# Up projection by seven products of quadrants per pair of column blocks, with weight sums formed by DMA

## Chip, cores and metric

The kernel runs on one core of one Trainium2 chip. The metric is the time of one execution in microseconds, measured on the device.

## What is computed

One decoder layer over 512 tokens of width 1024 in float32: two attention mixers with an output projection, and an MLP. The change concerns only the MLP at the end:

```
h  = rms_norm(x2, ln2_g)                      # 512 x 1024
a  = relu(h @ w_up) ** 2                      # w_up 1024 x 4096
y  = x2 + a @ w_down                          # w_down 4096 x 1024
```

## The kernel before

TensorE (PE) multiplies in a 32-bit format that keeps part of the mantissa, so each factor is held as a high and a low half: ScalarE (ACT) copies a tile into its high half, VectorE (DVE) subtracts that from the tile to get the low half, and each product takes three matmuls (high by high, high by low, low by high). For weights these are `split_hi` and `split_lo`; a tile ("piece") of 128 x 1024 weights, 512 KB, passes through `raw`, which has 3 slots, into the halves `w_hi` and `w_lo`, which have 5 (`RING`).

SyncE (SP) loads the pieces in the order of `PIECES`, piece `n` into slot `n % 3`. It waits in order: for each piece until the low half of the piece three before is done (`raw_free`). All its transfers go through one queue (q1). GpSimd (POOL) has another (q0).

The up projection computes the transpose, one block of 128 columns of `w_up` at a time, 32 blocks; each is 8 chunks of 128 inputs by three matmuls over all 512 tokens. The first 4 blocks (`STARTED`) are done in parts among the last steps of the output projection; the other 28 follow one another in banks S and O, ACT takes each from its bank with a Relu, DVE squares it in place in `a_all`. Nothing else is asked of DVE and ACT there than this and the split of one piece per block.

The down projection multiplies `a` by `w_down` in 8 steps of 4 blocks. Each step is a 2 x 2 by 2 x 2 product of quadrants done with seven products `m1` to `m7` (256 tokens by 256 inputs by 512 outputs), 56 jobs in the order of `JOBS`: first `m2`, `m5`, `m1` of all steps, then `m3`, `m4`, `m6`, `m7` of all steps. Per job DVE forms the difference of two quadrants of `a` where the product needs one (`factor_of`: five of the seven products), the low half of the factor and of the weight (`job_lo`); ACT forms the high halves (`job_hi`). PE may be up to 8 factors behind (`S_RING`). At the end of a product DVE adds its bank to `x` (`product_in`) before the bank is used by the next product.

The four sums of weight quadrants that `m3`, `m4`, `m6`, `m7` need are formed by DMA in DRAM: SP copies one quadrant to `down_sums` (32 copies of 512 KB, one behind each raw load from `COPY_FROM` on), and POOL, once the copies of a group of 8 have landed, adds the other onto it with an accumulating DMA (`add_sum`, 32 of them, two in flight). The sums are then loaded as raw pieces.

```
            for k in range(len(SUM_JOBS)):
                add_sum(k)
```

Of the kernel before, what the change touches and what calls it, by code (L numbers as in the profile page):

```python
# [60 lines left out]

STEPS = N_UP // 4
# [3 lines left out]
FACTOR = {"m1": ((0, 0), (1, 1)), "m2": ((1, 1), (1, 0)), "m5": ((0, 1), (0, 0)), "m3": ((0, 0), None),  # L66
          "m4": ((1, 1), None), "m6": ((1, 0), (0, 0)), "m7": ((0, 1), (1, 1))}
DIFFS = [job for job in JOBS if FACTOR[job[0]][1]]
SUMS = {"m3": (1, 3), "m4": (2, 0), "m6": (0, 1), "m7": (2, 3)}
SUM_JOBS = JOBS[3 * STEPS:]  # L70
MORE, S_RING, S_TMP = 4, 8, 3
FIRST_UP = N_UP - RING

def weight_pieces():
# [17 lines left out]
    add("up", N_UP, 1024)  # L92
# [12 lines left out]
N_WEIGHTS = PIECE_AT["quad", (0, 0)]  # L105
COPY_FROM = PIECE_AT["cmp", 0]
# [60 lines left out]
STARTED = 4  # L167
# [31 lines left out]
DENSE += [("up", f) for f in range(N_UP)]  # L199


def last_user(piece):

    what, i, _, _ = PIECES[piece]
    if what in ("uq", "ukv"):
        return (what, NT - 1, 1)
    if what == "wo":
        return ("wo", i // 4, WO_LAST[i // 4], i // 2 % 2)
    if what == "up":
        return (what, i)  # L210
    return (what, NT - 1)
# [97 lines left out]
def build(nc, a, out, known):  # L309
    with ExitStack() as ctx:  # L310
# [101 lines left out]
        s_hi = place("s_hi", S_RING * 512, F32R, at=r_down).rearrange("p (b j s) -> p b j s", b=S_RING, j=2)  # L412
        s_lo = place("s_lo", S_RING * 512, F32R, at=r_down + S_RING * 2048).rearrange("p (b j s) -> p b j s", b=S_RING, j=2)
        s_tmp = place("s_tmp", S_TMP * 512, at=r_down + S_RING * 4096).rearrange("p (b j s) -> p b j s", b=S_TMP, j=2)
        w_diff = place("w_diff", 1024, at=r_down + S_RING * 4096 + S_TMP * 2048)
# [10 lines left out]

        def job_halves(d):

            if d >= RING + MORE:
                return job_halves(d - RING - MORE)  # L430
            if d < RING:
                return halves_of(PIECE_AT["up", FIRST_UP + d])
            cols = slice(2 * (d - RING), 2 * (d - RING) + 2)
            return [h[:, cols, :].rearrange("p k s -> p (k s)") for h in (act_hi, act_lo)]

        def quadrant(of, i):
            rows, k = of
            return a_all[:, 4 * i + 2 * k:4 * i + 2 * k + 2, 2 * P * rows:2 * P * rows + 2 * P]

        def factor(d):  # L440

            m, i = JOBS[d]
            one, other = FACTOR[m]
            return s_tmp[:, DIFFS.index((m, i)) % S_TMP, :, :] if other else quadrant(one, i)

# [42 lines left out]
        sum_copied, sum_added = [signal(f"sum_copied{b}", 16) for b in range(4)], [signal(f"sum_added{b}", 16) for b in range(2)]  # L488

# [16 lines left out]
        part_in, factor_diff, job_used = signal("part_in"), signal("factor_diff"), signal("job_used")  # L506
        y_done = signal("y_done")
# [5 lines left out]
        sums_dram = nc.dram_tensor("down_sums", [len(SUM_JOBS), P, 1024], F32, kind="Internal").ap()  # L513

# [20 lines left out]
        def used_by(n):  # L535
# [3 lines left out]
            if what == "up":  # L539
# [1707 lines left out]
```

## Time and profile before

| | |
|---|---|
| median of 3 runs | 663.47 us (663.19 to 663.6) |
| the profiled execution | 663.92 us |
| its span, first to last instruction | 662.1 us |
| busy: PE | 648.5 us, 98% |
| busy: DVE | 444.7 us, 67% |
| busy: ACT | 338.2 us, 51% |
| busy: POOL | 113.3 us, 17% |
| granted PE clock, mean | 0.997 |
| DMA q1 (SP): share of the 16 engines | 36.0% |
| DMA q0 (POOL): share of the 16 engines | 15.3% |

The profile is one execution. Its rows give the start and length of each instruction, groups of them by line, what an idle engine waited for, and the packets of the DMA queues. A matmul's shown length is longer than the step from one to the next, since they overlap: what a matmul costs is read from the distance between starts. The page's slices of the span show PE at 9 or more tenths in nearly all of them, and DMA at 9 and more between the 22nd and 29th of 40.

### The profile page before, as it was taken

The numbers are of one execution on the slowest core, as the hardware profiler recorded it, in microseconds if no ns is written. First come the engines' busy times: TensorE is split into PE (matmuls) and PEld (weight loads), VectorE is DVE, ScalarE is ACT, GpSimd is POOL, SyncE is SP. The second block draws the span as 40 slices with busy tenths as digits, with TensorE's granted clock in tenths as the row PEclk, the third lists the DMA queues.
The fourth block names the chain that finished last, engine by engine and source line by source line (L and its number), as shares of the span: only waits on it lengthen the run. The fifth ranks groups of instructions, "written<-read, shape, count | busy, mean of one in ns | idle before, by whom it ended". The sixth has DMA issues, their size and how long they took to land.

```text
span 662.1 us, 10368 instructions
## 1 busy us (share of the span) xinstructions
PE 648.5 (98%) x3685; PEld 551.4 (83%) x3685; DVE 444.7 (67%) x827; ACT 338.2 (51%) x696; POOL 113.3 (17%) x169
## 2 busy tenths in 40 slices
PE   8999999999999999999999999999999999799998
PEld 5999888887789888888998888888888888588886
DVE  5666656589887879888524333333378999988855
ACT  6554675567896647574422222222245556665530
POOL 2426655222320101010111112111000000000000
PEclk9999999999999999999999999999999999899999
DMA  8341307260409215220499999999412444676623
GB/s 288 122 163 36 128 32 231 95 254 1 128 14 361 73 64 192 100 93 1 147 249 310 324 256 223 219 219 234 138 63 72 133 133 147 188 222 200 195 80 127
DMA packets 26469, 103.60 MB, mean 156 GB/s; under 512 B 3464, under 2 KB 3848, under 8 KB 25906
## 3 DMA queue, kind: packets, MB, share of 16 engines
q1 hardware_dynamic: 20610, 82.68, 36.0%
q0 software_dynamic: 5664, 20.20, 15.3%
q8 instruction: 30, 0.49, 0.3%
q14 instruction: 21, 0.17, 0.1%
q10 hardware_dynamic: 144, 0.07, 0.0%
HBM read 100.78 MB, written 35.70 MB: 206 GB/s over the span
## 4 chain that ended last, share of the span: by engine, by line
PE 80%; DVE 12%; issue 3%; ACT 3%; DMA 2%; SPq 0%; DVEq 0%; ACTq 0%
PE bank L1715 11%; PE bank L1717 11%; PE bank L1716 11%; PE bank L2064 9%; PE bank L2062 9%; PE bank L2063 9%; PE bank L1735 7%; PE bank L1967 3%; DVE s_lo L1629 2%; PE bank L1910 2%; PE bank L1949 2%; DVE w_lo L1633 2%; DVE act_lo L1633 2%; PE bank L1921 1%; PE bank L1922 1%
## 5 line engine op out<-in xcount | busy, mean ns | idle before, releaser
L2062 PE MATMUL bank<-act_hi,w_hi 128*128 128x512 f32 (+3 forms) x280 | 103.9, 371 | 0.0
L2064 PE MATMUL bank<-act_hi,w_lo 128*128 128x512 f32 (+3 forms) x280 | 103.6, 370 | 0.0
L2063 PE MATMUL bank<-act_lo,w_hi 128*128 128x512 f32 (+3 forms) x280 | 103.6, 370 | 0.0
L1715 PE MATMUL bank<-w_hi,act_hi 128*128 128x512 f32 (+3 forms) x224 | 89.2, 398 | 1.5 <-DVE w_lo L1154 0.6
L1656 DVE TENSOR_TENSOR a_all<-a_all 128x512 f32<-128x512 f32 x32 | 22.2, 692 | 93.6 <-ACT a_all L1134 93.6
L1717 PE MATMUL bank<-w_hi,act_lo 128*128 128x512 f32 (+3 forms) x224 | 79.7, 356 | 0.0
L1716 PE MATMUL bank<-w_lo,act_hi 128*128 128x512 f32 (+3 forms) x224 | 79.7, 356 | 0.0
L1134 ACT ACTIVATE a_all<-bank 128x512 f32<-128x512 f32 x32 | 19.1, 598 | 116.1 <-PE bank L2064 116.1
L1154 DVE TENSOR_TENSOR w_lo<-raw,w_hi 128x1024 fp32r<-128x1024 f32 (+3 forms) x56 | 63.6, 1143 | 11.0 <-ACT w_hi L820 11.0
L956 ACT ACTIVATE p_buf<-s_buf,stats 128x128 f32<-128x128 f32 (+3 forms) x96 | 53.7, 560 | 32.9 <-PE bank L1735 18.1
L2063 PEld LDWEIGHTS bank<-act_lo,w_hi 128*128 128x128 f32 x280 | 52.7, 188 | 8.8
L2064 PEld LDWEIGHTS bank<-act_hi,w_lo 128*128 128x128 f32 x280 | 52.7, 188 | 8.7
L2062 PEld LDWEIGHTS bank<-act_hi,w_hi 128*128 128x128 f32 x280 | 52.7, 188 | 8.7
L820 ACT ACTIVATE w_hi<-raw 128x1024 fp32r<-128x1024 f32 (+3 forms) x56 | 54.2, 979 | 7.4 <-PE bank L1717 4.1
L1715 PE MATMUL bank<-w_hi,s_hi 128*128 128x512 f32 (+1 forms) x130 | 50.2, 386 | 0.0
L1717 PE MATMUL bank<-w_hi,s_lo 128*128 128x512 f32 (+1 forms) x130 | 50.1, 386 | 0.0
L1716 PE MATMUL bank<-w_lo,s_hi 128*128 128x512 f32 (+1 forms) x130 | 50.1, 386 | 0.0
L1715 PEld LDWEIGHTS bank<-w_hi,act_hi 128*128 128x128 f32 x224 | 42.1, 188 | 9.5 <-issue 2.6
L1716 PEld LDWEIGHTS bank<-w_lo,act_hi 128*128 128x128 f32 x224 | 42.3, 189 | 5.9 <-issue 1.2
L1717 PEld LDWEIGHTS bank<-w_hi,act_lo 128*128 128x128 f32 x224 | 42.1, 188 | 5.4
L1735 PE MATMUL bank<-consts,p_buf 128*128 128x128 f32 x248 | 45.0, 279 | 1.2 <-ACT p_buf L956 0.5
L797 POOL DMA_DIRECT2D down_sums<-w_down x32 | 26.1, 827 | 109.4 <-DMA down_sums<-w_down 109.4
(260 smaller groups left out, 1404.6 us busy)
## 6 DMA issues: line engine op xcount, KB each, us to landing
raw<-weights SPq DMA_DIRECT2D x54, 512.0 KB, 5.5
down_sums<-w_down SPq DMA_DIRECT2D x32, 512.0 KB, 6.3
down_sums<-w_down POOLq DMA_DIRECT2D x32, 512.0 KB, 8.2
raw<-down_sums SPq DMA_DIRECT2D x32, 512.0 KB, 3.5
raw<-w_down SPq DMA_DIRECT2D x16, 512.0 KB, 3.4
x<-x SPq DMA_DIRECT2D x8, 512.0 KB, 6.8
raw<-weights SPq DMA_DIRECT2D x7, 384.0 KB, 4.3
bias<-bias_by_distance POOLq DMA_DIRECT2D x1, 2048.0 KB, 9.1
```

The costliest lines, as they stand in the source:

```text
L797: pool.dma_start(sums_dram[k], a["w_down"][SUMS[m][1], step], accum_op=ALU.add, max_dma_last_dim=4096).then_inc(*sum_added[k % 2].mark(k))
L820: ins = act.activation(hi[:, 0:width], raw[:, n % RAW, 0:width], ACT.Copy)
L956: act.activation(p_buf[:, n % 2, 0:nk], s_buf[:, n % 2, 0:nk], ACT.Exp, scale=-1.0, bias=neg_max[:, m:m + 1], accum_out=den[:, d:d + 1]).t ...
L1154: ins = dve.tensor_tensor(lo[:, 0:width], raw[:, n % RAW, 0:width], hi[:, 0:width].bitcast(F32), ALU.subtract)
L1633: dve.tensor_tensor(lo, src, hi.bitcast(F32), ALU.subtract).then_inc(*lo_done.mark(JOBS[d]))
L1715: pe.matmul(dst, a_h, w_h, start=start, stop=False, skip_group_check=onto)
L1716: pe.matmul(dst, a_h, w_l, start=False, stop=False, skip_group_check=onto)
L1717: return pe.matmul(dst, a_l, w_h, start=False, stop=stop, skip_group_check=onto)
L1735: ins = pe.transpose(bank[0:m, i * step:i * step + k], tile, ident[0:k, 0:k])
L2062: pe.matmul(dst, h[:, ws], act_hi[:, k, cols], start=k == 0, stop=False)
L2063: pe.matmul(dst, h[:, ws], act_lo[:, k, cols], start=False, stop=False)
L2064: ins = pe.matmul(dst, l[:, ws], act_hi[:, k, cols], start=False, stop=k == KD - 1)
```

## The change

**Up projection.** Blocks 4 to 31 are taken in 14 pairs (`PAIRS`). A pair is a 2 x 2 (two blocks, two halves of the 1024 inputs) by 2 x 2 (two halves of the inputs, early and late 256 tokens) product of quadrants, done with seven products of 256 columns (`pair_product`: 4 chunks by three matmuls). It has three weight pieces: `P` with two quadrants as they are, `A` and `B` with sums of two quadrants. A seventh factor `d`, a difference of the two quadrants of `P`, is formed by DVE in place in `raw` (`diff_of`), and split into halves of its own (`diff_hi`, `diff_lo`). So the raw slot of a `P` piece is free only after `diff_lo`. PE's order within pair p: `A`, `D`, then `P` of pair p+1, then `B` of pair p (in the last pair the first job of the down projection stands in the place of `P`).

**Sums of `w_up`.** They are formed as those of `w_down`: 28 copies by SP to `up_sums` (two behind each of the first eight pieces from `cmp` on, then one behind each), and 28 accumulating DMAs by POOL in 7 batches of 4 (`add_up`): batches 0 to 3 among POOL's small steps of the attention phase, batch 4 after the first up block, batches 5 and 6 after `A` of pairs 0 and 1. The 32 copies for `w_down` move behind the pieces from `P` of pair 0 to `A` of pair 10, one each; its 32 adds wait for `A` of pair 3 and on, three for each pair.

**The tokens' side.** The five sums and differences G1, G3, G4, G6, G7 of quadrants of `h` are formed from the transposed rows (`factor_sum`, 11 operations by DVE with the second use of G4, `factor_hi_of` 10 by ACT, `factor_low` 10 by DVE), around the first four up blocks; for tokens 256 to 511 ACT keeps a copy of the transposed rows (4 copies).

**Out of the banks.** For each pair ACT copies the `A` bank (`keep`), DVE adds it to the `P` bank (`cross_out`), adds the `D` bank to the kept copy (`first_out`, two operations), and adds that to the `B` bank (`diagonal_out`); ACT then does Relu and Square, two passes for each half of the pair. `B` accumulates onto the bank that `P` opened.

**Down projection.** `m3` joins the first group of products (`m2`, `m5`, `m3`, `m1`), so its sums are loaded there. Per step DVE forms two differences of quadrants in place in `a_all` when the step's blocks are done (`row_diffs`), and three of the seven products need a difference of their own instead of five. `product_in` is called four or six jobs after a product's last job instead of eight.

The diff, cut to its core:

```diff
-JOBS = [(m, i) for i in range(STEPS) for m in ("m2", "m5", "m1")]
-JOBS += [(m, i) for i in range(STEPS) for m in (("m3", "m4", "m6", "m7") if i else ("m3", "m6", "m7", "m4"))]
+GROUP_A, GROUP_B = ("m2", "m5", "m3", "m1"), ("m4", "m6", "m7")
+JOBS = [(m, i) for i in range(STEPS) for m in (GROUP_A if i < STEPS - 1 else ("m2", "m5", "m1", "m3"))]
+JOBS += [(m, i) for i in range(STEPS) for m in (GROUP_B if i else ("m6", "m4", "m7"))]
...
+SUM_JOBS = [job for job in JOBS if job[0] == "m3"] + JOBS[4 * STEPS:]
...
+    add("up", STARTED, 1024)
+    add("P", 1, 1024)
+    for p in range(PAIRS):
+        add("A", p + 1, 1024, first=p)
+        if p + 1 < PAIRS:
+            add("P", p + 2, 1024, first=p + 1)
+        add("B", p + 1, 1024, first=p)
     for i in range(STEPS):
         out.extend(("quad", (q, i), 1024, False) for q in (0, 3))
-    out.extend(("sum", job, 1024, False) for job in JOBS[3 * STEPS:])
+        out.append(("sum", ("m3", i), 1024, False))
+    out.extend(("sum", job, 1024, False) for job in JOBS[4 * STEPS:])
...
+COPIES = {}
+for _k in range(2 * PAIRS + len(SUM_JOBS)):
+    _at = _k // 2 if _k < 16 else _k - 8
+    COPIES.setdefault(PIECE_AT["cmp", 0] + _at, []).append(("up", _k) if _k < 2 * PAIRS else ("down", _k - 2 * PAIRS))
...
             what, i, _, split = PIECES[n]
+            if what == "P":
+                return lo_done.at(("d", i))
...
+            x_, z_ = (D, S)[p % 2]
+            return x_, z_, T[p % 2][:, 0:2 * P]
...
+                elif what in ("A", "B"):
+                    k = 2 * i + int(what == "B")
+                    sp.wait_ge(*up_added[k // BATCH].at(BATCH * (k // BATCH) + BATCH - 1))
+                    source = up_sums[k]
+                else:
+                    source = a["w_pairs"][i, 0] if what == "P" else a["w_down"][i[0], i[1]] if what == "quad" else a["weights"][n, :, 0:width]
...
+                for kind, k in COPIES.get(n, ()):
+                    if kind == "up":
+                        sp.dma_start(up_sums[k], a["w_pairs"][k // 2, 0]).then_inc(*up_copied[k // BATCH].mark(k))
+                    else:
+                        m, step = SUM_JOBS[k]
+                        sp.dma_start(sums_dram[k], a["w_down"][SUMS[m][0], step]).then_inc(*sum_copied[k // 8].mark(k))
...
+            def add_up(b):
+                pool.wait_ge(*up_copied[b].at(BATCH * b + BATCH - 1))
+                for k in range(BATCH * b, BATCH * b + BATCH):
+                    pool.dma_start(up_sums[k], a["w_pairs"][k // 2, 1 + k % 2], accum_op=ALU.add,
+                                   max_dma_last_dim=4096).then_inc(*up_added[b].mark(k))
...
                 m, step = SUM_JOBS[k]
+                pool.wait_ge(*dense_done.at(("A", 3 + k // 3)))
                 pool.wait_ge(*sum_copied[k // 8].at(8 * (k // 8) + 7))
                 if k >= 2:
                     pool.wait_ge(*sum_added[k % 2].at(k - 2))
                 pool.dma_start(sums_dram[k], a["w_down"][SUMS[m][1], step], accum_op=ALU.add,
                                max_dma_last_dim=4096).then_inc(*sum_added[k % 2].mark(k))
...
+            for b in range(4, len(up_added)):
+                pool.wait_ge(*dense_done.at(("up", 0) if b == 4 else ("A", b - 5)))
+                add_up(b)
...
+                    if t >= 2:
+                        act.wait_ge(*turned.at(("ln2", t, half)))
+                        act.activation(kept_rows(t, half), TD[bank_of("T", ("ln2", t, half))].rearrange("p (k s) -> p k s", k=4), ACT.Copy)
...
+            def diff_hi(p):
+                act.wait_ge(*weight_diff.at(p))
+                if p >= 2:
+                    act.wait_ge(*dense_done.at(("D", p - 2)))
+                n = PIECE_AT["P", p]
+                act.activation(d_halves[p % 2][0], raw[:, n % RAW, 0:512], ACT.Copy).then_inc(*hi_done.mark(("d", p)))
+            def squared(key, tile, scale):
+                act.activation(tile, tile, ACT.Relu, scale=scale).then_inc(*pair_relu.mark(key))
+                act.wait_ge(*pair_relu.at(key))
+                act.activation(tile, tile, ACT.Square).then_inc(*sq_done.mark(key))
+            def keep(p):
+                if p >= 2:
+                    act.wait_ge(*pair_out.at(("diagonal", p - 2)))
+                act.wait_ge(*dense_done.at(("A", p)))
+                act.activation(pair_sum(p), pair_banks(p)[1].rearrange("p (h s) -> p h s", h=2), ACT.Copy).then_inc(*pair_kept.mark(p))
+            def cross_square(p):
+                act.wait_ge(*pair_out.at(("cross", p)))
+                squared(("cross", p), cross(p), 1.0)
+            def diagonal_square(p):
+                act.wait_ge(*pair_out.at(("diagonal", p)))
+                squared(("diagonal", p), diagonal(p), -1.0)
             ln_his(1, [0])
             to_hi(("mix", 1, 0), act_hi[:, 4:8, 0:P], 4, P)
...
+            for p in range(PAIRS):
+                if p + 2 < PAIRS:
+                    split_hi(PIECE_AT["P", p + 2])
+                if p == PAIRS - 1:
+                    job_hi(0)
+                if p:
+                    diagonal_square(p - 1)
+                keep(p)
+                cross_square(p)
+                if p + 2 < PAIRS:
+                    diff_hi(p + 2)
+                if p + 1 < PAIRS:
+                    split_hi(PIECE_AT["B", p + 1])
+                if p + 2 < PAIRS:
+                    split_hi(PIECE_AT["A", p + 2])
+            job_hi(1)
+            job_hi(2)
+            diagonal_square(PAIRS - 1)
+            for d in range(3, len(JOBS)):
                 job_hi(d)
...
+            def diff_of(p):
+                n = PIECE_AT["P", p]
+                piece_ = raw[:, n % RAW, :]
+                dve.wait_ge(*lo_done.at(n))
+                dve.tensor_tensor(piece_[:, 0:512], piece_[:, 0:512], piece_[:, 512:1024], ALU.subtract).then_inc(*weight_diff.mark(p))
+            def diff_lo(p):
+                n = PIECE_AT["P", p]
+                hi, lo = d_halves[p % 2]
+                dve.wait_ge(*hi_done.at(("d", p)))
+                dve.tensor_tensor(lo, raw[:, n % RAW, 0:512], hi.bitcast(F32), ALU.subtract).then_inc(*lo_done.mark(("d", p)))
...
+            def cross_out(p):
+                x_, _, _ = pair_banks(p)
+                dve.wait_ge(*pair_kept.at(p))
+                dve.tensor_tensor(cross(p), halves(x_)[:, ::-1, :], pair_sum(p), ALU.add).then_inc(*pair_out.mark(("cross", p)))
+            def first_out(p):
+                w_ = pair_banks(p)[2]
+                z = pair_sum(p)
+                dve.wait_ge(*dense_done.at(("D", p)))
+                dve.wait_ge(*pair_out.at(("cross", p)))
+                dve.tensor_tensor(z[:, 0, :], z[:, 0, :], w_, ALU.subtract)
+                dve.tensor_tensor(z[:, 1, :], z[:, 1, :], w_, ALU.add).then_inc(*pair_out.mark(("first", p)))
+            def diagonal_out(p):
+                x_, _, _ = pair_banks(p)
+                dve.wait_ge(*dense_done.at(("B", p)))
+                dve.wait_ge(*pair_out.at(("first", p)))
+                dve.tensor_tensor(diagonal(p), halves(x_), pair_sum(p), ALU.add).then_inc(*pair_out.mark(("diagonal", p)))
+            def row_diffs(i):
+                dve.wait_ge(*sq_done.at(("diagonal", 2 * i - 1) if i else STARTED - 1))
+                dve.tensor_tensor(quadrant((0, 1), i), quadrant((0, 0), i), quadrant((0, 1), i), ALU.subtract)
+                dve.tensor_tensor(quadrant((1, 0), i), quadrant((1, 0), i), quadrant((1, 1), i), ALU.subtract).then_inc(*uv_done.mark(i))
             ln_lows(1, "ln2", [0])
             mix_lows(1, 0)
...
+                if p:
+                    diagonal_out(p - 1)
+                if p + 2 < PAIRS:
+                    split_lo(PIECE_AT["P", p + 2])
+                if p == 0:
+                    factor_low("G6", 1)
+                    factor_low("G6", 0)
+                if p == PAIRS - 1:
+                    job_lo(0)
+                cross_out(p)
+                if p + 2 < PAIRS:
+                    diff_of(p + 2)
+                first_out(p)
+                if p + 2 < PAIRS:
+                    diff_lo(p + 2)
+                if p + 1 < PAIRS:
+                    split_lo(PIECE_AT["B", p + 1])
+                if p + 2 < PAIRS:
+                    split_lo(PIECE_AT["A", p + 2])
+                if p == 1:
+                    row_diffs(0)
+                if p and p % 2 == 0:
+                    row_diffs(p // 2)
+                if p == PAIRS - 2:
+                    factor_of("m1", 0)
+                    factor_of("m2", 0)
+            factor_of("m5", 0)
+            job_lo(1)
+            diagonal_out(PAIRS - 1)
+            row_diffs(STEPS - 1)
+            factor_of("m1", 1)
...
+                at = d - 4
+                if at == JOB_AT["m2", STEPS - 1]:
                     for t in range(2):
...
+            def pair_product(dst, w, g, start=True, onto=False):
+                g_h, g_l = rows_factor(g)
...
+                for k in range(KD // 2):
+                    pe.matmul(dst, h[:, k * P:(k + 1) * P], g_h[:, k, :], start=start and k == 0, stop=False, skip_group_check=onto)
+                    pe.matmul(dst, h[:, k * P:(k + 1) * P], g_l[:, k, :], start=False, stop=False, skip_group_check=onto)
+                    ins = pe.matmul(dst, l[:, k * P:(k + 1) * P], g_h[:, k, :], start=False, stop=k == KD // 2 - 1, skip_group_check=onto)
+                return ins
...
+            def own_products(p):
...
+                elif p == 1:
+                    pe.wait_ge(*relu_done.at(1))
+                else:
+                    pe.wait_ge(*pair_out.at(("diagonal", p - 2)))
+                h, l = piece("P", p)
+                pair_product(x_[:, 0:2 * P], (h[:, 512:1024], l[:, 512:1024]), "G4")
+                pair_product(x_[:, 2 * P:4 * P], (h[:, 0:512], l[:, 0:512]), "G3", start=False, onto=True).then_inc(*dense_done.mark(("P", p)))
...
+            def sum_products(p):
...
+                    pe.wait_ge(*pair_out.at(("first", p - 2)))
+                h, l = piece("A", p)
+                pair_product(z_[:, 0:2 * P], (h[:, 0:512], l[:, 0:512]), "B22")
...
+                    pe.wait_ge(*g_sum.at(("G6", 0)))
+                pe.wait_ge(*lo_done.at(("d", p)))
+                pair_product(w_, d_halves[p % 2], "G1").then_inc(*dense_done.mark(("D", p)))
...
+            def last_products(p):
...
+                pe.wait_ge(*pair_out.at(("cross", p)))
+                h, l = piece("B", p)
+                pair_product(x_[:, 2 * P:4 * P], (h[:, 0:512], l[:, 0:512]), "G6", start=False, onto=True)
+                pair_product(x_[:, 0:2 * P], (h[:, 512:1024], l[:, 512:1024]), "G7", start=False, onto=True).then_inc(*dense_done.mark(("B", p)))
...
+            own_products(0)
+            for p in range(PAIRS):
+                sum_products(p)
+                if p + 1 < PAIRS:
+                    own_products(p + 1)
+                else:
+                    job(0)
+                last_products(p)
+            for d in range(1, len(JOBS)):
                 job(d)
```

## Rows read from the trace of the kernel before

**Rows 1.** Busy time by stage: us, then busy (count) by engine, PE clock, DMA share, GB/s.

```profile
350.00:375.00 25.00, 25.00 (x112) 20.71 (x111) 8.90 (x9) 6.18 (x8) 4.05 (x5) 1.00 1.05 315
376.00:460.00 84.00, 84.00 (x372) 69.58 (x371) 30.56 (x32) 24.47 (x32) 16.25 (x20) 1.00 0.99 233
```

**Rows 2.** Timeline of PE, blocks of 256 and of 512 columns: start us, us, engine, line.

```profile
313.08 0.28 PE L2062 MATMUL bank<-act_hi,w_hi 128*128 128x256 f32 x1
...
314.40 0.28 PE L2064 MATMUL bank<-act_hi,w_lo 128*128 128x256 f32 x1
...
350.37 0.39 PE L2062 MATMUL bank<-act_hi,w_hi 128*128 128x512 f32 x1
...
352.64 0.39 PE L2063 MATMUL bank<-act_lo,w_hi 128*128 128x512 f32 x1
```

**Rows 3.** Timeline of PE in the down projection, where `m6` begins.

```profile
575.87 0.62 PE L1715 MATMUL bank<-act_hi,s_hi 128*128 128x512 f32 x1 [4.33 <-DVE x L1652]
...
579.27 0.48 PE L1717 MATMUL bank<-act_hi,s_lo 128*128 128x512 f32 x1
```

**Rows 4.** Busy time of the two us behind that wait, columns as in rows 1.

```profile
576.00:578.00 2.00, 2.00 (x6) 1.52 (x7) 2.00 (x4) 0.18 (x1) 0.00 (x0) 0.51 0.58 203
```

**Rows 5.** DVE groups by shape, 420 to 662 us: busy us, mean ns.

```profile
L1633 DVE TENSOR_TENSOR w_lo<-raw,w_hi 128x1024 fp32r<-128x1024 f32 x29 | 35.4, 1221 | 4.3 <-ACT w_hi L1129 4.3
L1629 DVE TENSOR_TENSOR s_lo<-s_tmp,s_hi 128x512 fp32r<-128x512 f32 x40 | 27.4, 685 | 3.4 <-ACT s_hi L1120 3.3
...
L1652 DVE TENSOR_TENSOR x<-x,bank 128x512 f32<-128x512 f32 x19 | 12.2, 683 | 11.0 <-PE bank L1717 10.7
```

**Rows 6.** ACT groups by shape, 420 to 662 us.

```profile
L1129 ACT ACTIVATE w_hi<-raw 128x1024 fp32r<-128x1024 f32 x29 | 30.5, 1050 | 6.5 <-DMA raw<-down_sums 6.4
L1120 ACT ACTIVATE s_hi<-s_tmp 128x512 fp32r<-128x512 f32 x40 | 25.2, 630 | 31.0 <-DVE s_tmp L1643 18.1 <-PE bank L1717 12.9
...
L1134 ACT ACTIVATE a_all<-bank 128x512 f32<-128x512 f32 x15 | 9.0, 598 | 54.8 <-PE bank L2064 54.8
```

**Rows 7.** Timeline of ACT, Relu of the fourth up block.

```profile
348.45 0.60 ACT L1134 ACTIVATE a_all<-bank 128x512 f32<-128x512 f32 x1 [1.14 <-PE bank L2064]
```

**Rows 8.** Timeline of DVE, last low halves of the normalised rows.

```profile
333.80 1.29 DVE L1168 TENSOR_TENSOR act_lo<-bank,act_hi 128x512 fp32r<-128x512 f32 x2 [4.38 <-ACT act_hi L833]
341.04 0.69 DVE L1656 TENSOR_TENSOR a_all<-a_all 128x512 f32<-128x512 f32 x1 [5.95 <-ACT a_all L1134]
```

**Rows 9.** Timeline of SP, raw loads in the up projection.

```profile
356.81 0.33 SPq L625 DMA_DIRECT2D raw<-weights  x1
...
362.25 0.33 SPq L625 DMA_DIRECT2D raw<-weights  x1
```

**Rows 10.** DMA, 350 to 375 us: packets, MB, share; issues, KB each, us to landing.

```profile
q1 hardware_dynamic: 881, 5.25, 52.4%
q0 software_dynamic: 700, 2.61, 52.2%
...
down_sums<-w_down POOLq DMA_DIRECT2D x5, 512.0 KB, 9.3
raw<-weights SPq DMA_DIRECT2D x5, 512.0 KB, 11.7
down_sums<-w_down SPq DMA_DIRECT2D x5, 512.0 KB, 13.1
```

**Rows 11.** DMA, 376 to 460 us, no copies left.

```profile
q1 hardware_dynamic: 2335, 9.00, 29.8%
...
down_sums<-w_down POOLq DMA_DIRECT2D x20, 512.0 KB, 7.8
raw<-weights SPq DMA_DIRECT2D x15, 512.0 KB, 6.7
```

**Rows 12.** DMA, 470 to 545 us, neither copies nor adds.

```profile
raw<-w_down SPq DMA_DIRECT2D x15, 512.0 KB, 3.4
```

**Rows 13.** Timeline of POOL at the start of the sparse attention.

```profile
173.22 0.53 POOL L746 MEMSET v_diag<- 128x512 f32 x1 [13.39 <-PE bank L1910]
```

**Rows 14.** The page's group of the accumulating DMAs on POOL.

```profile
L797 POOL DMA_DIRECT2D down_sums<-w_down x32 | 26.1, 827 | 109.4 <-DMA down_sums<-w_down 109.4
```

More of the change, by code:

```diff
@@ L198 @@
 DENSE += [("wo", *job) for job in WO_JOBS]
-DENSE += [("up", f) for f in range(N_UP)]
+DENSE += [("up", f) for f in range(STARTED)]
 def last_user(piece):
@@ L1613, in _, with weight_difference @@
             after(("wo", 1, 0, 1))
+            diff_of(0)
+            for g in ("G4", "G1", "G7"):
+                factor_low(g, 1)
+            diff_lo(0)
             ln_lows(0, "ln2")
+            factor_sum("G3", 1)
+            for g in ("G4", "G1", "G7"):
+                factor_sum(g, 0)
+            factor_low("G3", 1)
+            factor_low("G4", 0)
+            factor_sum("G3", 0)
+            factor_low("G1", 0)
+            factor_low("G7", 0)
+            factor_low("G3", 0)
+            factor_sum("G6", 0)
+            after(("up", 1))
+            diff_of(1)
+            after(("up", 2))
+            diff_lo(1)
+            after(("up", 3))
+            def weight_difference(i):
+                for q in (0, 3):
+                    n = PIECE_AT["quad", (q, i)]
+                    dve.wait_ge(*raw_in[n % RAW].at(n))
+                if i:
+                    dve.wait_ge(*lo_done.at(("m1", i - 1)))
+                else:
+                    dve.wait_ge(*dense_done.at(("D", PAIRS - 2)))
+                n = PIECE_AT["quad", (0, i)]
+                dve.tensor_tensor(w_diff, quads(raw[:, n % RAW, :]), quads(raw[:, (n + 1) % RAW, :]), ALU.subtract).then_inc(*dve_step.mark(("w_diff", i)))
             def job_lo(d):
@@ L1620, in job_lo @@
                 if m == "m5":
[L1621 to L1627 removed]
+                    weight_difference(i)
@@ L1684, in _ @@
             for t in range(2):
-                product_in("m6", t, 2 + t, 1, ALU.add, "m3", last=True)
+                product_in("m6", t, 2 + t, 1, ALU.subtract, "m3", last=True)
             product_in("m7", 0, 0, 0, ALU.add, "m4", last=True)
@@ L2154, in job @@
                         pe.wait_ge(*part_in.at(("m3", 2, 1)))
-                        for lo, bank in ((0, dst), (256, O[0])):
+                        for lo, bank in ((0, dst), (1, O[0])):
                             for j in range(2):
-                                ws = slice(512 * j + lo, 512 * j + lo + 256)
-                                ins = three(bank[:, 0:256], (s_hi[:, d % S_RING, j, rows], s_lo[:, d % S_RING, j, rows]), 256,
-                                            (h[:, ws], l[:, ws]), bool(lo) and j == 0, j == 1, not lo)
+                                ins = three(bank[:, 0:256], (s_h[:, j, rows], s_l[:, j, rows]), 256,
+                                            (h[:, 2 * j + lo, :], l[:, 2 * j + lo, :]), bool(lo) and j == 0, j == 1, not lo)
                             ins.then_inc(*mixed.mark((m, t) if lo else "last half"))
```

278 lines of the change are left out of this document (183 added, 95 removed).

## Prediction

> **What bounds the kernel now.** I read the busy times by stage first. In the up projection PE is busy for the whole of every stage while DVE and ACT work a third of the time, and the DMA engines are full [rows 1]: the stage goes at PE's pace, and its transfers are late without anyone waiting. Then PE's timeline, for the price of a matmul: 11 steps of 256 columns take 1.32 us, 0.120 each; 10 steps of 512 take 2.27 us, 0.227 each [rows 2]. The 28 blocks are 28 x 24 x 0.227 = 152.5 us, the 56 jobs after them 56 x 12 x 0.227 = 152.5 us. They begin at 348.4 [rows 7]; 348.4 + 305.0 is 653.4, and the span ends at 662.1. Of the 8.7 us between, 4.33 are one wait for DVE where `m6` takes the bank of `m2` [rows 3]; behind it the clock granted is 0.51, so 1.2 GHz instead of 2.4 [rows 4], and 8 steps take 3.40 us instead of 1.82. That place costs 5.9 us; the rest is the last product's way out. Last I read the DMA queues, because the change adds much there.
>
> **PE's part.** A pair takes 7 x 12 = 84 matmuls of 256 columns, 84 x 0.120 = 10.08 us, where two blocks took 48 x 0.227 = 10.9. For 14 pairs 141.1 us against 152.5: 11.4 us less, if nothing makes PE wait. The count of jobs in the down projection stays 56.
>
> **DVE and ACT per pair.** DVE: three low halves of 1024 columns at 1.22; `diagonal_out`, `cross_out`, `diff_of`, `diff_lo` at 0.685; `first_out` twice at no more than that; two `row_diffs` for every second pair [rows 5]. That is 3.66 + 2.74 + at most 1.37 + 0.69 = 8.5 us. ACT: three high halves at 1.05, `keep` at 0.60, four passes and `diff_hi` at 0.63 [rows 6]: 6.9 us. Both fit in 10.08, so neither is the bound by its total.
>
> **The loop through one raw slot.** What matters is an order. Slot by slot, `P` of pair p+4 can be loaded only when `diff_lo(p+3)` is done, and that stands at the end of a chain that begins with the landing of `P` of p+3: `split_hi` 1.05, the two passes for the pair before 1.26 and `keep` 0.60, all three queued on ACT in that order; `cross_out` 0.685 on DVE; two passes 1.26 and `diff_hi` 0.63 on ACT; `diff_lo` 0.685 on DVE. That is 6.2 us [rows 5, 6], then the load. One turn per pair: a pair cannot take less than 6.2 us plus the time L from issue to landing. `cross_out` also releases `B` on PE, so PE waits with the loop. L is 3.4 us when nothing else moves [rows 12]: 9.6 us, under PE's 10.08. With two adds in flight it is 6.7 [rows 11]: 12.9 us. Behind copies, with adds, it is 11.7 [rows 10]. The old order had no such loop: its raw pieces were taken every 5.44 us [rows 9] and five halves deep.
>
> **What the DMA engines are asked.** During the pairs SP issues three loads a pair and, up to `A` of pair 10, three copies of the down sums with them; POOL issues 12 adds of `up_sums` by pair 1 and from pair 3 on three adds a pair. The old trace has that very mix: from 350 to 375 us, five loads, five copies, five adds in 25 us with the engines full, the queues sharing them 52.4 to 52.2 [rows 10]. One of each per 5.0 us, so three of each per 15.0 us. The upper end is q1 by itself: there two transfers were issued every 5.44 us [rows 9] and the loads were still 11.7 us behind, so 2.72 us a transfer beside adds, 6 x 2.72 = 16.3 us. The lower end, if adds pause now and then, is 13.5. I take 15.3 for pairs 1 to 9, whose `P` load queues behind copies, and 12.9 for pairs 10 and 11. Pairs 12 and 13 wait for no `P` load: 10.1 and, with a job of 2.7 in the place of `P`, 9.9.
>
> **Start of the pairs.** The factors of the tokens' side give DVE 21 operations of 0.685 around 316 to 348 us and ACT 14 of about 0.6. DVE sits idle 4.38 us before its last low halves and 5.95 us after them [rows 8], and the first four blocks run on PE meanwhile, so I cost them at nothing; without that cover the worst is that `G3` is late by some 3 us. But `P` of pair 2 can load only after `diff_lo(1)`, near 350; it lands at 354 to 356, and ACT takes it before `keep(0)`. Splitting it (1.05 + 1.22), two low halves of G6 (1.37) and `cross_out` end near 360, while PE could begin `B` of pair 0 at 358.4. Wait 1 to 3 us: pair 0, with its own `P` and that of pair 1 in front, takes 12.96 + 2.0 = 15.0.
>
> **Earlier stages.** The first 16 copies go two behind a piece; loads there come early enough (the pieces from `cmp` to `w1` are split long after they land), so nothing. POOL's first four adds are issued where it idles 13.39 us [rows 13], at 0.83 each [rows 14]; `bias_ct`, `gain_ln2` queue behind them on q0 and are needed later. Four copies on ACT in `ln_his`, 0.60 each: 0 to 2.4 us; I take 0, as ACT is not what PE waits for there.
>
> **Into and through the down projection.** The third job (`m3`) stands on DVE behind `diagonal_out(13)`, which needs `B` of pair 13, then `row_diffs(7)`, which needs ACT's two passes: 0.685 + 1.26 + 1.37 + 0.685 + 1.9 = 5.9 us after `B`, while PE has one job, 2.7: a wait of 3.2 us (0 if DVE's overlaps help, hardly more). In the first group DVE then needs 4 x 1.9 + 1.22 + 3 x 0.685 = 10.9 us per four jobs, PE 10.9: level. Where `m6` begins, `product_in` of `m2` now stands four jobs after its last instead of eight and DVE has two differences less per step, so the 5.9 us go: three jobs (8.2 us) lie between, DVE needs 1.4 + 1.9.
>
> **Sum.** Pairs: 15.0 + 9 x 15.3 + 2 x 12.9 + 10.1 + 9.9 = 198.5, less the job of 2.7 in it, 195.8 against 152.5: +43.3. Then -5.9 and +3.2: +40.6. The profiled execution took 663.92 us (span 662.1 and 1.8 around it), 0.45 above the median, less than the 0.2% (1.3 us) that a measurement can tell. 663.9 + 40.6 = 704.5; I say 704. Its own range, from 13.5 and 16.3 us a pair and the two waits: 686 to 716.
>
> PE will wait about 5 us in each of these pairs, as long as the wait after which the clock fell [rows 3, 4]. I give that no price: from `cross_out` over `B` and the next `A` to the next `cross_out` PE's part of a pair is 7.0 us, and 12.8 with every matmul at 1.2 GHz, still less than 15.3.
>
> **Rivals.**
> - *The transfers stay hidden* (other side): q1 gets its loads through as if alone, L is 3.4 us, the loop 9.6, and PE sets the pace. 141.1 + 1.5 instead of 152.5, then -5.9 and +3.2: 651. For it: loads are small in share without copies [rows 11]. Against it: the engines are full already [rows 1]. It decides below L = 3.9 us (10.08 - 6.2). Chance 0.17.
> - *Only the single load's wait counts*: SP's copies drain between loads, and each pair pays L = 6.7. 15.0 + 11 x 12.9 + 20.0 - 2.7 = 174.2, +21.7 - 2.7: 683. For it: the loop leaves q1 idle stretches. Against: six transfers a pair. Chance 0.13.
> - *A transfer beside adds always costs its time twice*: without copies q1 used 29.8% of 84 us for 9.00 MB, 17.2 pieces [rows 11], so 1.46 us of engine time each. Six of them doubled are 17.5 us a pair with copies; a single load lands after 2 x 1.46 and the 1.94 that 3.4 us [rows 12] leave over, 4.9, so 11.0 a pair. 15.0 + 9 x 17.5 + 2 x 11.0 + 20.0 - 2.7 = 211.8, +59.3 - 2.7: 720. For it: the even shares of rows 10. Against it: ten transfers and five adds did pass in 25 us there, where this price makes 29 for the transfers, and a single load took 6.7, not 4.9. Chance 0.06. The Trainium skill has this as a rule ("DMA: Bandwidth & Descriptors", Queues, rings and completion order: each DMA engine goes round its queues, one packet from each); the even shares agree with it, the 6.7 us do not, and where they differ the sum above goes by the rows.
> - *Gain and loss cancel* near 664: 0.03.
>
> **How the numbers follow.** The forecast has 0.61. Range 660 to 722: it leaves out the first rival and little else. Faster 0.18, same 0.03, slower 0.79.
>
> **What would show it.** Right: pairs 15 to 16 us apart up to pair 9, about 13 after; PE idle before each `B` for DVE's `cross_out`, ACT idle before `split_hi` of a `P` piece for its DMA; loads of `up` landing in 8 to 12 us; no wait at `m6`. Wrong: `P` loads landing in under 4 us, pairs 10.1 us apart. The step most likely to fail is the sharing of the DMA engines between the queues.

## The result, and the profile after

The changed kernel takes 701.72 us (median of 4 runs, 701.01 to 703.13), the kernel before 663.54 us on the same chip: a ratio of 1.0575, 95% interval 1.0553 to 1.0597. Slower by 38 us; the forecast was 704, in a range of 660 to 722. The profiled execution took 701.01 us with a span of 699.1, so 37.0 of span against before.

Where the 37.0 us lie is read off four starts in PE's timeline. Before, the fifth block and the first job:

```profile
348.25 0.45 PE L2062 MATMUL bank<-act_hi,w_hi 128*128 128x512 f32 x1
...
500.65 0.39 PE L1715 MATMUL bank<-w_hi,s_hi 128*128 128x512 f32 x1
```

After, the first pair and job 1:

```profile
350.04 0.33 PE L2420 MATMUL bank<-g_all,w_hi 128*128 128x256 f32 x1
...
540.87 0.40 PE L2003 MATMUL bank<-w_hi,s_all 128*128 128x512 f32 x1
```

The pairs begin 1.8 us later than the blocks did. Job 0 (2.7 us) runs inside the last pair: the 14 pairs take 540.87 - 350.04 - 2.7 = 188.1 us where 28 blocks took 152.4, so +35.7. The rest, 699.1 - 540.87 + 2.7 = 160.9 us, stands against 662.1 - 500.65 = 161.4: the down projection is 0.5 us shorter.

The waits of PE from 340 us to the end (engine and line, whom it waited for: us in total, times, longest):

```profile
PE bank L2420 <- DVE a_all L1830: 16.4, 9, 3.8
PE bank L2420 <- DVE a_all L1814: 15.0, 11, 3.0
PE bank L2003 <- issue: 3.3, 2, 3.1
PE bank L2003 <- DVE act_lo L1892: 0.5, 1, 0.5
```

L1814 is `cross_out`, ahead of `B`; L1830 is `diagonal_out`, ahead of the next pair's own products. The wait of 4.33 us at `m6` [rows 3] has no counterpart. What ACT waited for in the pairs, 350 to 545 us:

```profile
ACT w_hi L915 <- DMA raw<-w_pairs: 42.5, 11, 4.9
ACT w_hi L915 <- DMA raw<-up_sums: 32.0, 16, 4.5
```

Both kinds of pieces come late: the `P` pieces (`raw<-w_pairs`) 11 times, and the sums for `A` and `B` 16 times. The second kind explains PE's second place of waiting. DVE's queue has the low halves of `B` and `A` ahead of the next `diagonal_out`; at 383.37 ACT gets a piece of `up_sums` after 4.45 us of waiting, DVE splits it, works off two row differences, and only then adds the diagonal for which PE has been standing:

```profile
383.37 1.06 ACT L915 ACTIVATE w_hi<-raw 128x1024 fp32r<-128x1024 f32 x1 [4.45 <-DMA raw<-up_sums]
...
384.46 1.23 DVE L1314 TENSOR_TENSOR w_lo<-raw,w_hi 128x1024 fp32r<-128x1024 f32 x1 [4.28 <-ACT w_hi L915]
385.61 0.69 DVE L1835 TENSOR_TENSOR a_all<-a_all 128x512 f32<-128x512 f32 x1
386.21 0.69 DVE L1836 TENSOR_TENSOR a_all<-a_all 128x512 f32<-128x512 f32 x1
386.81 0.69 DVE L1830 TENSOR_TENSOR a_all<-bank,spare 128x512 f32<-128x512 f32 x1
...
387.55 0.38 PE L2420 MATMUL bank<-g_all,w_hi 128*128 128x256 f32 x1 [3.82 <-DVE a_all L1830]
```

The stretch 365 to 500 us in one row (busy us of PE, PEld, DVE, ACT, POOL with their instructions, granted clock, DMA share, GB/s), and its queues with the transfers issued in it (count, KB, median us to landing):

```profile
365.00:500.00 135.00, 106.53 (x773) 103.27 (x772) 69.96 (x93) 59.99 (x82) 20.42 (x25) 0.91 1.04 306
```
```profile
q0 software_dynamic: 3863, 14.06, 53.2%
q1 hardware_dynamic: 4745, 27.13, 50.3%
...
down_sums<-w_down SPq DMA_DIRECT2D x23, 512.0 KB, 13.1
down_sums<-w_down POOLq DMA_DIRECT2D x21, 512.0 KB, 9.3
raw<-up_sums SPq DMA_DIRECT2D x20, 512.0 KB, 12.3
raw<-w_pairs SPq DMA_DIRECT2D x9, 512.0 KB, 8.7
```

PE works 106.5 of 135 us, DVE and ACT about half, the DMA engines all of it (the share of 1.04 is read as full). A good part of PE's work is slow work: 773 matmuls at the 0.120 us of full clock are 92.8 us, and the granted clock was 0.91. A `P` load takes 8.7 us: 6.2 + 8.7 = 14.9 is the length of the pairs that the loop gives. The distance from one `keep` (L1229) to the next shows them singly; all experiments below use the same measure (pair p is the step from `keep` of pair p-1 to that of pair p):

| kernel | `keep` to `keep`, us, from pair 0 to pair 13 | sum |
|---|---|---|
| the changed kernel | 15.9 17.7 12.3 12.7 13.4 16.1 15.2 14.8 15.6 12.1 12.6 8.3 10.5 | 177.4 |
| loads only | 11.1 9.5 9.7 10.1 10.1 10.1 10.1 10.1 10.1 10.1 10.1 10.4 10.2 | 131.5 |
| copies early | 15.2 13.9 9.5 12.1 12.8 13.6 12.9 13.4 12.5 11.9 12.8 8.3 10.7 | 159.8 |
| no down adds | 16.0 18.1 11.2 9.2 10.2 9.6 10.1 9.3 10.8 9.2 10.0 10.4 10.1 | 144.2 |
| split later | 13.5 18.8 15.4 11.4 14.5 13.5 17.4 14.4 16.9 11.4 12.6 11.5 10.1 | 181.3 |
| spread | 11.2 10.0 9.9 10.1 10.2 9.9 10.1 10.6 9.6 10.1 10.2 10.3 10.2 | 132.3 |
| spread, split later | 14.0 12.6 12.6 11.4 12.6 11.4 12.8 11.4 12.6 11.4 12.6 11.4 10.1 | 157.0 |

### The profile page after: what moved, and what is told of

Its sections match the earlier page's. It is cut to its first block, busy times and chain, and to the rows that moved or that the text cites. A ratio compares the mean times of both kernels' runs of the same rounds, so it can differ in the third digit from the quotient of the medians.

```text
span 699.1 us, 11730 instructions
## 1 busy us (share of the span) xinstructions
PE 653.0 (93%) x4189; PEld 575.7 (82%) x4189; DVE 498.4 (71%) x915; ACT 393.8 (56%) x784; POOL 137.1 (20%) x197
## 4 chain that ended last, share of the span: by engine, by line
PE 69%; DMA 14%; ACT 7%; DVE 7%; issue 3%; SPq 0%; ACTq 0%; DVEq 0%
PE bank L2003 14%; PE bank L2005 14%; PE bank L2004 14%; DMA raw<-w_pairs 8%; PE bank L2023 7%; DMA raw<-up_sums 6%; PE bank L2255 3%; PE bank L2198 2%; ACT w_hi L915 2%; PE bank L2237 2%; PE bank L2420 2%; PE bank L2421 1%; PE bank L2422 1%; ACT a_all L1220 1%; PE bank L2352 1%
## 5 line engine op out<-in xcount | busy, mean ns | idle before, releaser
L1314 DVE TENSOR_TENSOR w_lo<-raw,w_hi 128x1024 fp32r<-128x1024 f32 (+3 forms) x70 | 80.7, 1161 | 76.9 <-ACT w_hi L915 76.9
L2420 PE MATMUL bank<-g_all,w_hi 128*128 128x256 f32 x168 | 51.4, 306 | 16.4 <-DVE a_all L1830 16.4
L2420 PE MATMUL bank<-act_hi,w_hi 128*128 128x256 f32 x168 | 50.8, 302 | 15.0 <-DVE a_all L1814 15.0
L2003 PE MATMUL bank<-w_hi,s_all 128*128 128x512 f32 x140 | 54.9, 392 | 3.4 <-issue 3.3
L2004 PE MATMUL bank<-w_lo,s_all 128*128 128x512 f32 x140 | 54.5, 389 | 0.0
L2005 PE MATMUL bank<-w_hi,s_all 128*128 128x512 f32 x140 | 54.5, 389 | 0.0
L2421 PE MATMUL bank<-g_all,w_hi 128*128 128x256 f32 x168 | 50.1, 298 | 0.0
L2420 PEld LDWEIGHTS bank<-g_all,w_hi 128*128 128x128 f32 x168 | 34.9, 208 | 18.2 <-DVE a_all L1830 18.2
L2422 PE MATMUL bank<-g_all,w_lo 128*128 128x256 f32 x168 | 49.9, 297 | 0.0
L2422 PE MATMUL bank<-act_hi,w_lo 128*128 128x256 f32 x168 | 49.4, 294 | 0.0
L2421 PE MATMUL bank<-act_lo,w_hi 128*128 128x256 f32 x168 | 49.4, 294 | 0.0
L2420 PEld LDWEIGHTS bank<-act_hi,w_hi 128*128 128x128 f32 x168 | 34.2, 204 | 17.3 <-DVE a_all L1814 16.4
## 6 DMA issues: line engine op xcount, KB each, us to landing
down_sums<-w_down SPq DMA_DIRECT2D x32, 512.0 KB, 11.5
raw<-up_sums SPq DMA_DIRECT2D x28, 512.0 KB, 10.9
```

The lines of the kernel that those rows point to most:

```text
L1314: ins = dve.tensor_tensor(lo[:, 0:width], raw[:, n % RAW, 0:width], hi[:, 0:width].bitcast(F32), ALU.subtract)
L2003: pe.matmul(dst, a_h, w_h, start=start, stop=False, skip_group_check=onto)
L2004: pe.matmul(dst, a_h, w_l, start=False, stop=False, skip_group_check=onto)
L2005: return pe.matmul(dst, a_l, w_h, start=False, stop=stop, skip_group_check=onto)
L2420: pe.matmul(dst, h[:, k * P:(k + 1) * P], g_h[:, k, :], start=start and k == 0, stop=False, skip_group_check=onto)
L2421: pe.matmul(dst, h[:, k * P:(k + 1) * P], g_l[:, k, :], start=False, stop=False, skip_group_check=onto)
```

## The experiments

Two theories at first. *Engines full*: a pair lasts as long as the DMA engines need for its loads, copies and adds, and each load's landing time stretches until that is so. *Loop*: a pair lasts 6.2 us of ACT's and DVE's order plus the landing of one load in its place on q1. Rivals beside them: the 256-column products, the low clock.

**Loads only.** Without copies and adds, each piece and sum loaded as one of its two addends:

```
-                    source = up_sums[k]
+                    source = a["w_pairs"][i, 1 + k % 2]
-                    source = sums_dram[k]
+                    source = a["w_down"][SUMS[i[0]][0], i[1]]
```

> Leaves the sums out: A and B pieces and the sums of the down projection are loaded straight from one of their two addends, and all 60 copies and 60 adds are gone; the arithmetic on the chip's engines is the same in shape. Theory 'transfers' (the pairs wait for what the DMA engines carry, whichever way): PE's 10.1 us a pair comes back, 188.1 us of pairs become 141 to 143, so 654 to 657 us. Rival 'products' (256-column products with their bank waits cannot keep PE busy, or the clock stays low, even when every piece is early): pairs stay at 12 us or more, 680 us or more.

653.92 us in the one run taken, span 652.0. From the second pair on the spacing is 9.5 to 10.4, and PE has one wait left in the pairs and the jobs behind them, that at the third job:

```profile
PE bank L1997 <- issue: 3.1, 1, 3.1
```

The products keep PE at 10.1 us a pair when the pieces come. By the same starts as above the 14 pairs take 493.79 - 349.88 - 2.7 = 141.2 us for 152.4: the arithmetic of the change is worth the 11 us that it was costed at, and everything above 654 us is owed to the transfers.

**Copies early.** Two copies behind each of the four `cmp` pieces as before, then three or four behind every piece up to the first `P`:

```
-    _at = _k // 2 if _k < 16 else _k - 8
+    _at = _k // 2 if _k < 8 else 4 + (4 * (_k - 8)) // 13
```

> Same work; the copies stand three or four behind each raw load from the third cmp-like piece of the attention part on, so that all 60 are issued before the pairs begin. Theory 'engines full' (a pair lasts as long as the DMA engines need for its transfers): a pair with three loads and three adds costs what pairs 10 and 11 cost now, 12.1 to 12.6, so pairs 1, 2 and 6 to 9 (now 14.8 to 17.7) lose about 3 us each: 680 to 685 us. Theory 'loop' (6.2 us plus the landing of one load): with the load at 6.7 us beside adds 12.9 a pair, 683 to 687. If copies do not matter: 701.

692.16 us (1.0416, 1.0394 to 1.0438; the profiled execution 695.56): less gain than either theory said. In the pairs the expected came: 159.8 instead of 177.4 us, 17.6 less. But they begin at 361.60 instead of 350.04. The loss is in the attention part, 215 to 260 us, first a wait of DVE, then the transfers issued from 200 to 255:

```profile
DVE x L1720 <- DMA x<-x: 10.5, 1, 10.5
```
```profile
x<-x SPq DMA_DIRECT2D x4, 512.0 KB, 19.1
```

The rows of `x` that are loaded again stood behind the copies, 19.1 us instead of 5.5, and DVE's residual waited for them. In the pairs the queues then read, 420 to 480 us:

```profile
q0 software_dynamic: 2085, 7.56, 68.3%
q1 hardware_dynamic: 1809, 6.62, 29.3%
...
down_sums<-w_down POOLq DMA_DIRECT2D x14, 512.0 KB, 8.0
raw<-up_sums SPq DMA_DIRECT2D x10, 512.0 KB, 9.2
raw<-w_pairs SPq DMA_DIRECT2D x5, 512.0 KB, 6.8
```

At 0.524 MB each q0 moved 14.4 adds in 0.683 x 60 us, 2.8 us of all 16 engines for one, and q1 12.6 loads in 0.293 x 60, 1.4 for one (estimates from these rows). Three of each are 12.6 us; pairs 4 to 11 took 11.9 to 13.6. And 6.2 + 6.8 is 13.0: both theories give this pair. Full engines alone do not decide between them, as the waits of SP and POOL in these 60 us show:

```profile
SPq L703 <- DVE d L1805: 49.4, 5, 10.6
SPq L703 <- DVE w_lo L1314: 9.7, 10, 1.1
```
```profile
POOL down_sums L889 <- DMA down_sums<-w_down: 45.0, 13, 5.1
POOL down_sums L889 <- PE bank L2422: 4.0, 1, 4.0
```

SP waits for a slot of `raw` in 59.1 of the 60 us, most of it for `diff_lo` (L1805), the end of the loop; POOL waits for its own adds to land, two in flight, and so fills what SP leaves. For pairs without copies the runs leave open which theory holds.

**No down adds.** The copies stay; the loads take the half-made sums:

```
-            for k in range(len(SUM_JOBS)):
-                add_sum(k)
```

> Leaves out the 32 adds that complete the sums of the down projection (their copies stay, and the loads wait for the copies). Theory 'engines full': from pair 3 on the engines have three loads at 1.46 and three copies at about 1.3, 8.3 us, less than PE's 10.1: pairs 3 to 11, now 124.8 us, take 91 to 95, so 668 to 672 us. Theory 'loop': the load stands behind a copy on its own queue and lands after 4.7 to 6 us, so 10.9 to 12.2 a pair, 675 to 687 us.

668.67 us in the one run taken, in the range of *engines full*. From 400 to 490 us, with three loads and up to three copies a pair:

```profile
400.00:490.00 90.00, 88.79 (x740) 88.58 (x740) 68.59 (x93) 59.11 (x82) 0.00 (x0) 1.00 0.74 262
```
```profile
raw<-w_pairs SPq DMA_DIRECT2D x8, 512.0 KB, 3.4
```

PE is busy 88.79 of 90 us at full clock, the DMA share is 0.74. *Loop* had the load 4.7 to 6 us behind a copy on its own queue; the `P` load landed in 3.4. As a formula the loop survives (6.2 + 3.4 is under 10.1); its price for standing behind a copy does not.

**Split later.** The same transfers with the loop cut open: on ACT `split_hi` of `P` behind `cross_square`, on DVE `split_lo` and `diff_of` behind `first_out`:

```
                 keep(p)
                 cross_square(p)
                 if p + 2 < PAIRS:
+                    split_hi(PIECE_AT["P", p + 2])
                     diff_hi(p + 2)
```

> Same work, same transfers, other order: ACT splits the P piece behind cross_square and DVE behind first_out, so keep and cross_out no longer wait for its landing, and the slot's loop is 1.05 + 1.22 + 0.69 + 0.63 + 0.69 = 4.3 us plus the landing where it was 6.2. Theory 'loop': pairs 1 to 11 lose 1.9 us each, 21 us in all, 681 us; lower still if PE's waits before B go altogether. Theory 'engines full': the transfers ask as much as before, loads just land later; 698 to 704 us.

704.87 us (1.0616, 1.0592 to 1.0641): just above what *engines full* allowed, and 24 us from what *loop* asked. From 365 to 500 us:

```profile
365.00:500.00 135.00, 103.29 (x760) 101.67 (x759) 69.85 (x92) 60.51 (x82) 20.45 (x25) 0.87 1.03 305
```
```profile
raw<-w_pairs SPq DMA_DIRECT2D x9, 512.0 KB, 7.8
```

The engines move 305 GB/s where they moved 306, although ACT has no wait for a `P` piece left in this kernel and the landing of one fell from 8.7 to 7.8 us: 4.3 + 7.8 is 12.1, and pairs 1 to 9 took 15.1 on the mean. But this order has a chain of its own, which the same edit shows below with few transfers, so it is not as clean a test as it was meant to be.

**More products.** The product for `D` three times over in ten pairs:

```
+                for _ in range(2 if p < 10 else 0):
+                    pair_product(w_, d_halves[p % 2], "G1")
                 pair_product(w_, d_halves[p % 2], "G1").then_inc(*dense_done.mark(("D", p)))
```

> The changed kernel, with the product for D computed three times over in each of the first ten pairs (24 more matmuls of 256 columns a pair, 2.9 us at full clock, the same result). Theory 'engines full', PE idle for want of pieces: PE's waits get shorter by as much, 700 to 708 us. Rival 'clock' (the low clock behind the waits is part of the cost): the clock stays up and the time falls, below 697. Rival 'PE is short of time in the pairs': 10 x 2.9 us more, 728 to 732 us.

701.99 us (698.86 to 705.85): nothing that can be told from 701.72. From 365 to 500 us:

```profile
365.00:500.00 135.00, 126.10 (x1014) 124.73 (x1014) 71.14 (x94) 60.20 (x83) 20.43 (x25) 0.97 1.04 307
```

241 more matmuls in the same 135 us, the clock 0.97 instead of 0.91, the same 307 GB/s: PE's idle time and its low clock in the pairs cost nothing, as the prediction had it.

**Spread.** All 60 copies spread over the attention part, few where `x` is loaded again, 13 behind the first `P` piece; all up adds before the pairs; four down adds before them, then one a pair, 14 along the jobs:

```
+_behind += [("wo", 6, 3), ("wo", 7, 3), ("up", 0, 2), ("up", 1, 2), ("up", 2, 2), ("up", 3, 2), ("P", 0, 13)]
...
-                pool.wait_ge(*dense_done.at(("A", 3 + k // 3)))
+                if 4 <= k < 4 + PAIRS:
+                    pool.wait_ge(*dense_done.at(("A", k - 4)))
```

> Same work; the 60 copies are spread over the attention part from the first nkv piece on, few where x is loaded again, 13 behind the first P piece where the engines stand idle; all 28 adds of the up sums are issued before the pairs; of the 32 down adds four are issued before the pairs, one in each pair, 14 along the down projection. Theory 'engines full': a pair then asks 3 x 1.5 + 2.8 = 7.3 us of the engines, PE's 10.1 sets the pace, and the time is near that of the kernel with loads only, 654 to 660 us. Rival 'loop': with one add in flight a P load takes 5 to 6.7 us, 6.2 + that is 11.2 to 12.9 a pair for 11 pairs, 667 to 685 us.

659.97 us (0.9943, 0.9920 to 0.9966; 656.57 to 664.17 in ten runs, the profiled one 663.0): the whole work, 132.3 us from `keep` to `keep` where it was 131.5 with loads only, and 0.6% under the kernel before, little, though the interval leaves out 1. The pairs begin at 351.76, and the first `B` waits 3.2 us:

```profile
PE bank L2429 <- DVE a_all L1823: 3.2, 1, 3.2
```

**Spread, split later.** The same with the order of the split-later kernel.

> As the spread kernel, and P pieces are split behind cross_square on ACT and behind first_out on DVE, so that the slot's loop is 4.3 us plus the landing. Theory 'engines full': as the spread kernel within 2 us. Rival 'loop': 1.9 us a pair less than the spread kernel as long as its pairs are above 10.1, so up to 20 us less.

679.87 us (1.0242, 1.0229 to 1.0255), 20 us slower than the spread kernel. Both theories missed: *engines full* had it within 2 us, *loop* up to 20 us faster; neither counted the chain that the new order makes. Its pairs take 11.4 to 12.8 us though `P` lands in 3.3. ACT's waits from 350 to 520 us:

```profile
ACT a_all L1229 <- DVE a_all L1838: 31.8, 12, 3.3
ACT d L1225 <- DVE raw L1806: 24.2, 12, 2.0
ACT a_all L1229 <- DVE a_all L1822: 10.6, 14, 0.8
```

ACT now stands before `diagonal_square` (L1838 is `diagonal_out`) and before `diff_hi`, times in which it used to split the `P` piece. So the given order costs nothing when the pieces are early, and the later split costs 20 us; with full engines the same edit cost 3 (704.87 to 701.72), and the intervals of the two ratios meet. An order that is 20 us worse is nearly hidden there. That, with the same GB/s under both orders, is what tells the theories apart: in the pairs with copies the engines' time, not the order, set the pace.

**Spread again.** Only 6 copies behind the first `P`, the last eight up adds 30 us later, no down add before the pairs, 19 along the jobs.

> As the spread kernel with fewer transfers just ahead of the pairs: 6 copies behind the first P piece instead of 13 (the rest behind earlier pieces), the last eight up adds issued 30 us later, no down add before the pairs, 13 down adds one in a pair and 19 along the down projection. In the spread kernel the pairs began 1.9 us later than in the kernel with loads only and the first B waited 3.2 us. Theory 'engines full' (those two are the transfers just ahead): 655 to 658 us. If they come from elsewhere: 660.

656.78 us (0.9895, 0.9881 to 0.9909), as *engines full* had it. PE's waits from 350 to 660 us:

```profile
PE bank L2011 <- issue: 3.1, 1, 3.1
PE bank L2428 <- DVE a_all L1822: 0.6, 1, 0.6
PE bank L2011 <- DVE w_lo L1900: 0.4, 1, 0.4
PE bank L2011 <- DVE act_lo L1900: 0.2, 1, 0.2
```

The 3.2 us ahead of the first `B` are 0.6. What is left is the third job's wait.

**Spread, jobs.** The kernel before this with `job_lo(2)` ahead of the last `diagonal_out`, `job_hi(3)` ahead of the last `diagonal_square`, and the last `row_diffs` a group later:

```
             job_lo(1)
+            job_lo(2)
             diagonal_out(PAIRS - 1)
-            row_diffs(STEPS - 1)
+            job_lo(3)
```

> As the kernel before it, and at the seam to the down projection the halves of jobs 2 and 3 are made ahead of the last diagonal's squares, and the last row differences are made a group later. The wait of 3.1 us at the third job is DVE's and ACT's order: 3 us less, 652 to 655 us. Rival: the wait moves on to the fourth or fifth job, since DVE has no time to spare in the first group: 655 to 658 us.

656.25 us (0.9888, 0.9868 to 0.9908), not to be told from the kernel before it. In the profiled execution (654.23, the fastest of six) the 3.1 us are gone, and others stand in their place, 350 to 660 us:

```profile
PE bank L2017 <- DVE w_lo L1901: 1.3, 2, 0.9
PE bank L2434 <- DVE a_all L1823: 1.0, 1, 1.0
PE bank L2017 <- DVE act_lo L1901: 0.8, 2, 0.5
```

The time is where the rival had it, and part of the wait moved on to other jobs, which wait for DVE's low halves (L1901).

## Why the prediction was right

**The pairs.** The bound was named rightly: full DMA engines, felt through late `P` pieces. 15.3 us was forecast for pairs 1 to 9; from `keep` of pair 0 to that of pair 9 it is 133.8 us, 14.9 each, between 12.3 and 17.7. The mix was as forecast: in these nine pairs q0 moved 13.44 MB and q1 28.62, at 0.524 MB each 2.8 adds and 6.1 loads and copies a pair. The single pairs follow what q0 moved: in the longest, pair 2, 2.03 MB (3.9 adds), although POOL issued none between 370.6 and 398.9 us, since the adds for `up_sums` issued before were still in flight; in pair 3, of 12.3 us, 0.59 MB. So adds pausing shortens a pair, as the lower end had it, once those in flight are done. The even split of [rows 10] came back, 53.2 to 50.3. The Trainium skill ("DMA: Bandwidth & Descriptors", Queues, rings and completion order) has each DMA engine take a packet from one queue after the other; those shares agree with it. The 68.3 to 29.3 of the copies-early kernel are not even; there SP stood waiting for slots, and q1 had few transfers.

**The size.** Pairs in all: 188.1 us instead of 195.8. Of the 7.7 us, 4.0 are in pairs 1 to 9, 1.1 in pairs 10 and 11 (24.7 for 25.8), 1.1 in pairs 12 and 13 (18.9 for 20.0), each taken from `keep` to `keep`, and 1.5 in pair 0 with the two ends (13.5 for 15.0). In the whole, three errors partly cancel: -7.7 in the pairs, +1.8 ahead of them and +2.2 behind them (-0.5 for -2.7). That the total came within 3 us of 704 is in part luck.

**The loop.** Its sum was right as a row of durations: 6.2 + 8.7 is 14.9, 6.2 + 6.8 is 13.0. As a cause, in the pairs with copies, it was only the way in which full engines show: cutting it open gained nothing. The prediction put 12.9 and 15.3 on the loop and the mix side by side; the mix was the term that mattered for pairs 1 to 9. For pairs 10 and 11, without copies, whether the loop or the engines set the pace stays open. That late `A` and `B` pieces would hold up PE at a second place was not foreseen (16.4 us of its 31.4 us of waits), nor did it need to be for the sum. PE was to wait about 5 us in each pair; it waited less, 31.4 us in all, since its matmuls ran slower.

**PE's part and the others.** 10.1 us a pair, shown by the loads-only kernel; DVE and ACT fit in it. No price on the clock: right, by the more-products kernel.

**Earlier stages, taken as 0 within 0 to 2.4.** 1.8. PE waits for ACT's `p_buf` 2.5 us from 285 to 310 where before it was 0.5, and just so in the loads-only kernel, so it is not the transfers. The four copies in `ln_his` on ACT are the likely cause; that was only argued.

**Down projection.** The 5.9 us at `m6` went, and the third job waited 3.1 where 3.2 was forecast:

```profile
546.86 0.47 PE L2003 MATMUL bank<-w_hi,s_all 128*128 128x512 f32 x1 [3.08 <-issue]
...
566.87 0.47 PE L2003 MATMUL bank<-w_hi,s_all 128*128 128x512 f32 x1
...
578.02 0.47 PE L2003 MATMUL bank<-act_hi,s_all 128*128 128x512 f32 x1
```

Mis-sized was "level": with DVE at 10.9 of 10.9 us, each four jobs of the first group take 11.15 (578.02 - 566.87), 0.25 too much six times, and 0.45 once, for DVE's `act_lo`. So about -0.5 us came of the forecast -2.7. That DVE is what stretched the six others is argued from its total, not read from a wait.

**The rivals.** *The transfers stay hidden* (651) came true only in the loads-only kernel (653.92), which leaves out the copies and adds, and in the spread ones, which have them elsewhere. *Only the single load's wait counts* (12.9 a pair) is near what the copies-early kernel shows once q1 has no copies (11.9 to 13.6 in pairs 4 to 11); in the changed kernel they did not drain between loads. *A transfer beside adds costs its time twice* (720) was too dear with copies, 14.9 a pair where it had 17.5, and too cheap without, 12.1 and 12.6 in pairs 10 and 11 where it had 11.0. With copies it failed by its price more than by its rule: in pairs 1 to 9 q1 took 53.5% of 133.75 us for 54.6 transfers, 1.31 us each and not 1.46, and six of these doubled are 15.7 (an estimate). A queue that gets half of full engines, and engines that carry three of each, are here nearly the same sum.

## What to carry to other kernels

TensorE work that is saved by sums made in DRAM is paid in DMA time: add up a stage's loads, copies and adds in engine time and compare with TensorE's pace, for here the same arithmetic with the same 120 copies and adds took 5.8% more or 1.0% less time than the kernel before by nothing but when they were issued. A loop through a buffer slot that ends in a load had no fixed length here while the DMA engines were full, so the order of instructions could be judged only once they were not. A full share alone does not say who fills the engines: look whether each queue's issuer waits for its own transfers or for a slot. And a transfer moved to an idle stretch still stands ahead of everything behind it on its queue.

## What the runs showed of the hardware

An accumulating DMA of 512 KB from DRAM to DRAM took about 2.8 us of all 16 engines' time, nearly twice the 1.56 us of a load (from 400 to 500 us in the loads-only kernel 27 loads' worth, 14.16 MB, took 42.2% of 100 us); both are estimates from these shares:

```profile
q1 hardware_dynamic: 3888, 14.16, 42.2%
```

With three adds a pair and no copies a `P` load landed in 6.8 us (copies early), beside copies alone in 3.4 (no down adds), beside one add a pair in 3.4 too (spread, 350 to 500 us). After the idle 3.1 us at the third job the granted clock stayed at full in the changed kernel (1.00 from 546.8 to 549.8 us, matmuls 0.227 us apart), while in the loads-only kernel the same wait was followed by a granted clock of 0.50, 1.2 GHz, from 499.7 to 502.7 us, matmuls 0.43 us apart; the difference is not explained here.
